# Causal and window masks of an attention layer: from added matmuls to products of the exponentials

## The edit

The mask matmuls of the window and selected stages are taken out. Instead VectorE multiplies the exponentials in PT, in place, by triangles of ones and zeros: one instruction for each score tile that has masked blocks, over one block (128 columns) or two at once (256 columns, taken with a stride where the blocks don't adjoin). The value products of such a tile wait for it. A score tile of the window stage always has one; of the selected stage, the last three tiles of each head have one. Two bf16 tiles of constants become one of five blocks.

```diff
-    c["c_trile"] = np.where(k <= q, 0.0, NEG).astype(np.float32)
-    c["c_trigt"] = np.where(k > q, 0.0, NEG).astype(np.float32)
+    le, gt = (k <= q).astype(np.float32), (k > q).astype(np.float32)
+    c["c_tri"] = np.stack([gt, gt, le, le, gt], 1)
...
+        def triangles(stage, ci, j):
+
+            blocks = []
+            for k_, qa, qb, c0 in tiles(stage, ci)[j]:
+                if stage != "c" and qa == k_ - 4 * ci:
+                    blocks.append((c0, "le"))
+                if stage == "w" and qb == k_ - 4 * ci + 2:
+                    blocks.append((c0 + (qb - qa) * 128, "gt"))
+            return blocks
...
                         for k_, qa, qb, c0 in parts:
-                            dg = k_ - 4 * ci
                             c1 = c0 + (qb - qa + 1) * 128
                             mm = pe.matmul(bank[b][:, c0:c1], keyT[:, g, k_ * 128:(k_ + 1) * 128],
                                            QT[:, hq, qa * 128:(qb + 1) * 128], start=c0 == 0, stop=False,
                                            skip_group_check=True)
-                            if qa == dg:
-                                mm = pe.matmul(bank[b][:, c0:c0 + 128], ident, trile, start=False, stop=False,
-                                               skip_group_check=True)
-                            if kind == "w_score" and qb == dg + 2:
-                                mm = pe.matmul(bank[b][:, c1 - 128:c1], ident, trigt, start=False, stop=False,
-                                               skip_group_check=True)
...
                     pe.wait_ge(*tok["exp", (n, g, r, kt), kind[0]])
+                    if triangles(kind[0], n % NCH, kt):
+                        pe.wait_ge(*tok["tri", (n, g, r, kt), kind[0]])
...
+                elif kind in ("w_score", "s_score"):
+                    _, n, g, r, j = st
+                    blocks = triangles(kind[0], n % NCH, j)
+                    if blocks:
+                        slot, _lo, _hi = tok["PT", st[1:], kind[0]]
+                        dve.wait_ge(*tok["exp", st[1:], kind[0]])
+                        first = {"gt gt": 0, "le le": 2, "le gt": 3, "le": 2}[" ".join(w for _, w in blocks)]
+                        gap = blocks[-1][0] // 128
+                        pt4 = PT[slot].rearrange("p (b q) -> p b q", b=4)[:, 0:gap + 1:max(1, gap)]
+                        dve.tensor_tensor(pt4, pt4, tri[:, first:first + len(blocks), :],
+                                          ALU.mult).then_inc(*up("dve_tri"))
+                        tok["tri", st[1:], kind[0]] = at("dve_tri")
```

More of the change, by code:

```diff
@@ L123, in build @@
         cmpmask = sb("cmpmask", [128, S], BF16)
-        trile = sb("trile", [128, 128], BF16)
-        trigt = sb("trigt", [128, 128], BF16)
+        tri = sb("tri", [128, 5, 128], BF16)
         ovl = sb("ovl", [128, 33], BF16)
@@ L207, in build @@
                  "act_ln", "act_proj", "act_cmp", "act_exp", "act_mask", "act_ret", "act_mix", "act_up",
-                 "dve_ln", "dve_proj", "dve_cmp", "dve_branch", "dve_topk", "dve_ret", "dve_res",
+                 "dve_ln", "dve_proj", "dve_cmp", "dve_branch", "dve_tri", "dve_topk", "dve_ret", "dve_res",
                  "ws_in0", "ws_in1", "ws_in2", "ws_in3", "kept_in0", "kept_in1", "kept_in2", "kept_in3",
@@ L1226, in pool_program @@
                     for dst, key in ((rt, "c_rt"), (onesb, "c_ones"), (cmpmask, "c_cmpmask"),
-                                     (trile, "c_trile"), (trigt, "c_trigt"), (ovl, "c_ovl")):
+                                     (tri, "c_tri"), (ovl, "c_ovl")):
                         pool.dma_start(dst, cd[key]).then_inc(*up("const_sw", 16))
```

## The computation

```python
def masked_softmax(s, mask):
    s = jnp.where(mask, s.astype(jnp.float32), NEG_INF)
    p = jax.nn.softmax(s, axis=-1)
    return jnp.where(mask, p, 0.0)
...
    wmask = (diff >= 0) & (diff < WINDOW) & (kpos[:, None, :] >= 0)      # window
    p_w = masked_softmax(s_w, wmask)
...
        mask = (kpos <= tc[None, None, :, None, None])[:, :, None]       # selected blocks
```

## Baseline

| | |
|---|---|
| median of 3 runs | 2209.9 us |
| profiled execution, its own time | 2216.74 us |
| its span, slowest core | 2215.6 us |
| spans of the eight cores | 2191.7 to 2215.6 us |
| TensorE matmuls busy | 1910.8 us (86%), 14192 matmuls |
| VectorE busy | 1091.0 us (49%), 2810 instructions |
| ScalarE busy | 1171.8 us (53%), 2321 instructions |
| chain of work that ended last | TensorE 62%, VectorE 11%, DMA 10%, ScalarE 8%, issue 8% |
| mask matmuls of the diagonal (L639) | 512, 104.4 us busy, mean 229 ns |

### Profiler output for the unedited kernel

How to read it: one execution, slowest core, us unless ns; L and a number is a source line. 1 busy time by engine, 2 the same in 40 slices (tenths; PEclk the granted TensorE clock), 3 DMA queues, 4 the chain that set the end, 5 groups by cost and what they waited for, 6 DMA issues and landing times.

```text
span 2215.6 us, 44754 instructions; the slowest of 8 cores (2191.7 to 2215.6 us)
## 1 busy us (share of the span) xinstructions
PE 1910.8 (86%) x14192; PEld 1014.8 (46%) x14192; DVE 1091.0 (49%) x2810; ACT 1171.8 (53%) x2321; POOL 45.9 (2%) x70
## 2 busy tenths in 40 slices
PE   3556888898899987989898988989889998899899
PEld 1244444454454444545454544545444544455444
DVE  5546644438444374433745565444744447443312
ACT  3235555545665445765564455654576544666451
POOL 2100011100000000000000000000000000000000
PEclk9856999999999998999999999999999999999999
DMA  9970399984332541223442344224432253222533
GB/s 181 168 172 2 98 178 197 184 250 144 140 109 83 181 168 54 104 87 126 155 177 96 146 163 168 105 96 170 153 114 107 78 199 135 77 77 78 190 139 127
DMA packets 74845, 297.96 MB, mean 134 GB/s; under 512 B 8896, under 2 KB 29504, under 8 KB 49024
## 3 DMA queue, kind: packets, MB, share of 16 engines
q1 hardware_dynamic: 42912, 240.55, 30.8%
q0 software_dynamic: 31712, 54.56, 13.3%
HBM read 279.39 MB, written 43.52 MB: 146 GB/s over the span
## 4 chain that ended last, share of the span: by engine, by line
PE 62%; DVE 11%; DMA 10%; ACT 8%; issue 8%; DVEq 0%; ACTq 0%; POOL 0%; SPq 0%; POOLq 0%
PE pb L776 19%; PE pb L760 16%; PE pb L635 6%; PE pb L664 4%; PE pb L744 3%; DMA kept<-sb_WS 2%; PE pb L540 2%; PE pb L485 2%; PE pb L552 2%; DMA sb_WS<-w_in 2%; DMA sb_WS<-w_up 2%; DMA sb_WS<-w_down 2%; ACT sb_PT L896 2%; PE pb L469 2%; DVE sb_xh L1170 1%
## 5 line engine op out<-in xcount | busy, mean ns | idle before, releaser
L896 ACT ACTIVATE sb_PT<-pb 128x512 bf16<-128x512 f32 (+2 forms) x880 | 441.3, 547 | 324.8 <-PE pb L664 187.8
L760 PE MATMUL pb<-sb_T,sb_WS 128*128 128x512 bf16 x2048 | 502.0, 393 | 26.2 <-DVE sb_state L1142 4.4
L776 PE MATMUL pb<-sb_WS,sb_actT 128*128 128x512 bf16 x2048 | 482.3, 382 | 7.7 <-DMA sb_WS<-w_down 4.0
L1178 DVE TENSOR_TENSOR sb_xh<-sb_xh,pb 128x512 f32<-128x512 f32 x256 | 175.2, 686 | 385.8 <-PE pb L776 384.8
L760 PEld LDWEIGHTS pb<-sb_T,sb_WS 128*128 128x128 bf16 x2048 | 195.6, 100 | 258.4 <-issue 70.6
L776 PEld LDWEIGHTS pb<-sb_WS,sb_actT 128*128 128x128 bf16 x2048 | 194.7, 98 | 223.0 <-issue 16.9
L930 ACT ACTIVATE sb_relu_t<-pb 128x512 f32<-128x512 f32 x256 | 152.7, 597 | 199.0 <-PE pb L760 197.0
L635 PE MATMUL pb<-sb_QT,sb_ksT 96*128 96x512 bf16 (+3 forms) x640 | 211.3, 355 | 10.0 <-ACT sb_QT L904 5.4
L664 PEld LDWEIGHTS pb<-sb_vs_aug,sb_PT 128*128 128x128 bf16 x2176 | 129.4, 98 | 111.7 <-issue 35.7
L935 ACT ACTIVATE sb_actT<-sb_relu_t 128x512 bf16<-128x512 f32 x256 | 161.3, 630 | 27.4 <-ACT sb_relu_t L930 0.8
L664 PE MATMUL pb<-sb_vs_aug,sb_PT 128*128 128x65 bf16 x2176 | 159.9, 194 | 16.8 <-ACT sb_PT L896 16.3
(11 more groups left out here) (170 smaller groups left out, 2311.6 us busy)
## 6 DMA issues: line engine op xcount, KB each, us to landing
sb_WS<-kept SPq DMA_DIRECT2D x175, 1024.0 KB, 6.0
kept<-sb_WS POOLq DMA_DIRECT2D x25, 1024.0 KB, 12.8
sb_xh<-x SPq DMA_DIRECT2D x32, 512.0 KB, 5.4
out<-sb_xh SPq DMA_DIRECT2D x32, 512.0 KB, 3.2
sb_xs<-x SPq DMA_DIRECT2D x28, 512.0 KB, 4.9
sb_WS<-w_up POOLq DMA_DIRECT2D x8, 1024.0 KB, 20.9
sb_WS<-w_down POOLq DMA_DIRECT2D x8, 1024.0 KB, 18.5
sb_WS<-w_in POOLq DMA_DIRECT2D x5, 1024.0 KB, 23.5
```

The costliest lines, as they stand in the source:

```text
L760: mm = pe.matmul(bank[b], w[:, kc, fs * 128:(fs + 1) * 128], T8[1][:, kc, :], start=kc == 0, stop=kc == 7, skip_group_check=True)
L776: mm = pe.matmul(bank[b], actT[fc % 4][:, fs, t * 128:(t + 1) * 128], w[:, fs, nh * 512:(nh + 1) * 512], start=fc % 2 == 0 and fs == 0, st ...
L896: act.activation(PT[slot][:, lo:hi], bank[b][:, lo:hi], AF.Exp, scale=0.125).then_inc(*up("act_exp"))
L1178: dve.tensor_tensor(dst, dst, bank[b], ALU.add).then_inc(*up("dve_res"))
```

## On the chip

New time over old: 1.0363, so slower.

With the change the kernel takes 2288.5 us (median of 4 runs, 2284.3 to 2293.4) against 2208.7 us before: a ratio of 1.0363, 95% interval 1.0346 to 1.0381. It is slower by 80 us, outside the predicted range.

A forecast was written before the change was run, and what follows sets the result against it. TensorE was taken to end last in the seven chunks carrying another chunk's dense products. A gain of about 40 us less losses of 31 us leaves 9 us, so 2210 becomes about 2201 us, range 2175 to 2233.

The forecast's parts named there:

- the 736 mask matmuls taken out: Window and selected stages: 736 at about 0.06 us make 44 us; about 4 us falls where TensorE waits anyway, gain about 40.
- the 432 products as VectorE's work: 304 of 256 columns and 128 of 128 added on VectorE, up to 167 us at fp32 prices; uncharged because VectorE has room.
- TensorE's waits for them: Value products wait for their VectorE product behind VectorE's queue: 14, 12 and 5 us, losses of 31 us.
- a mask matmul held TensorE for 0.06 us: In the seven chunks carrying another's dense products, each mask product with its weight load costs about 0.06 us, not 0.22.
- The start of the window stage: First products stand behind four compressed branches and top-k; value products about 2 us later in perhaps half of 16 places: 14 us.
- The ends of window and selected stages: Last value products follow their scores at once there: 32 places of about 0.4 us, 12 us lost.
- Delays elsewhere, with the first chunk: The first chunk and small delays behind branch chains, put at 5 us lost.
- The prediction's own sentence on the other side: VectorE's queue delays value products at nearly all 16 stage starts and after most branch chains: about 65 us against 40, 2235 us.

## Afterwards

### Why the prediction was wrong

The prediction was 2201 us: 40 us gained from the 736 mask matmuls taken out, nothing charged for the 432 products as VectorE's work, 31 us lost in TensorE's waits for them. The kernel took 2288.5 us. The main cause is that TensorE waits at the value products for VectorE, and runs at a lower clock for it. With the products kept but nobody waiting for them (written to scratch tiles, eight tiles for the exponentials instead of four, the masks left out of the result) the kernel took 1.0039 of the time before, with the wait 1.0363, so the wait is worth 0.0324 or 71 us of 2207; with four tiles as in the change it is 1.0059, so 67 us.

| step | predicted | measured |
|---|---|---|
| 736 mask matmuls out | -40 us | -16 us (run without any masks, 0.9928) |
| 432 products in VectorE's order, nobody waiting for them | 0 us | +24 us (0.9928 to 1.0039, some 10 us uncertain) |
| TensorE's waits for them | +31 us | +71 us (1.0039 to 1.0363) |
| sum | -9 us | +80 us |

So all three steps failed in size: the gain was put too high, the products' work was put at nothing, and the waits, which cost the most, at less than half. The measured steps are a sequence of runs, each with what came before it, and not independent prices. The prediction's own terms come out slightly higher if worked through (8 places of 2 us are 16, 32 of 0.4 us are 13), which changes nothing.

- **A matmul's slot is not a matmul's worth.** The reading that a mask matmul held TensorE for 0.06 us and not for the 0.22 us of its bar was sound. Without them TensorE was busy for 1866.9 instead of 1900.9 us on one core, and it was so at a lower clock: 0.955 instead of 0.960, which on 1867 us is 1867 x (1 - 0.955/0.960) = 10 us. The 34 us and these 10 are the 44 us of slots. But the prediction turned them into 40 us of time. The clock took back 10 and the gaps between matmuls, which grew from 288 to 298 us, took 10 more; that leaves 24 us, and the run gave 16 (10 to 21 us by its interval). Why the gaps grew was not separated; TensorE coming earlier to results that others had not finished would do it.
- **The products were not free.** The prediction charged nothing for them because VectorE had room. VectorE takes its steps in the program's order, so a product that waits for its exponential holds what stands behind it: VectorE stood 263 us in front of products for ScalarE. With nobody waiting for the products, TensorE's waits for two results of the retention on VectorE still rose, from 13.8 to 21.5 us (kz) and from 14.7 to 18.3 us (innb). How much of the 24 us is this and how much the 112 us of work itself was not separated. It is no separate part of the final loss either: in the kernel after, where TensorE waits for the products, its waits for kz on the same core are 11.3 us.
- **The waits had the right mechanism and too small a size.** In the kernel after, TensorE waited 110.4 us for products at 84 of the 432 tiles. The start of the window stage was named, at 8 of 16 places and 14 us; it was 10 places and 25.7 us, with waits up to 4.0 us. The ends of window and selected stages were put at 12 us; they were 28.3 and 17.7. Delays elsewhere, with the first chunk, were put at 5 us; they were 28.6 in the window stage and 10.1 in the selected one. What the prediction had looked at was branches and top-k. Of the 60 us in which a finished exponential waited for VectorE, the retention's steps took 28, which the order puts behind branches, inside the same stages. Not all of the 110 us is loss: waits for the exponentials at the value products, which these replaced, were 36 us before and 11 after.
- **Most of the wait is the place in the order.** Of the 110.4 us, 60.5 passed while VectorE was at other work and 20.1 in the product itself. Moving only the top-k away from the start of the window stage, with no work removed, saved 12 us. Cutting the products to one column saved 16 of the 80 us, but such a product still took 0.16 us of its 0.22 to 0.29, so what the work costs in full was not measured.
- **The clock was left out.** Compare the same core and the same 13,456 matmuls. With the products unwaited for, TensorE was busy for 1868.0 us at a granted clock of 0.953; with the wait, for 1906.9 us at 0.937. These 39 us are more than half of the 70 us between the two spans on that core, and no step of the prediction held them. The records grant either the full clock or half of it; 0.953 of 2201.7 us and 0.937 of 2271.6 us make 207 and 286 us at half clock, and half of the difference is 40 us. In one window stage eight dense matmuls behind a wait of 3.97 us ran at 0.50 and took 3.62 us, where they had taken 1.89 at 1.00. The Trainium skill (TensorE: Matmul & The Clock Gate, section "HAM oscillation — how this bites in real kernels") tells of a kernel whose matmuls start cold behind each wait for a DMA; in this stage the trace agrees, with a wait for VectorE.
- **The window stage is the place, but not the only one.** With its masks back as matmuls and only the selected stage changed, the kernel still took 1.0103 of the time before. So 57 of the 80 us belong to the window stage and 23 to the selected stage.

The prediction's own sentence on the other side, delays at nearly all 16 stage starts and after most branch chains, comes nearest to what happened, though fewer places were delayed than it says (10 of the 16 starts). Its 2235 us, 2 us outside the predicted range, kept the gain of 40 us and left out the clock.

### What to carry to other kernels

Before moving small work off the engine that ends last onto one with room, look at the order of the receiving engine and not at its busy share: list what stands ahead of each new step, from the moment its input is ready to the moment its result is wanted. If that list is longer than the slack of the consumer (here two score tiles, and none at a stage's end), the moved work puts the receiving engine on the path, as it did for 84 tiles here. Expect a new wait of TensorE to cost clock behind it as well (here 39 us on top of 31 us of added idle time), and price a removed matmul by a run without it.

### What the runs showed of the hardware

- A product of two bf16 tiles in SBUF took VectorE 160 ns for one column (in the run that cut the products to that), 223 ns for 128 and 288 ns for 256: 0.5 ns for each further column, and most of the time at these sizes is there whatever the size. Two fp32 products of the kernel before, 292 ns for 128 columns and 426 for 256, come to 1.05 ns a column. The Trainium skill (VectorE: DVE Perf Modes, section "What auto-detection actually checks") lets a two-source op on 16-bit tensors reach a mode that it calls 2×_1P, and no higher; the trace agrees, with half the time for each column.
- Waits of a few us are enough to lower TensorE's granted clock in a kernel that is otherwise dense. With nobody waiting for the products, one core had a mean clock of 0.953; with the waits (on the slowest core 84, 1.3 us on average, the longest 4.3) the same core had 0.937. Which of the waits did it was not separated.
